# S5 skip term on VectorE after a zero product, reordered front; tail with the last pair's products first, tile 0 summed by VectorE, halves and two store queues

### What is the reference?

```python
n = modulate(rmsnorm(x, p['norm1']), sh1, sc1)            # 384 tokens x 1024, float32
u, q, k, v, g, gate_a, gate_b = jnp.split(n @ p['w_in'], offsets, axis=-1)
# S5 mixer: diagonal complex scan over time, then
y = (jnp.einsum('blgp,gjp->blgj', x_re, c_re) - jnp.einsum('blgp,gjp->blgj', x_im, c_im)
     + d_skip.reshape(S5_GROUPS, S5_GROUP) * uf)          # the last line is the skip term
z = jax.nn.gelu(y)
...
x = x + gt1[:, None, :] * (merged @ p['w_out'])
n2 = modulate(rmsnorm(x, p['norm2']), sh2, sc2)
x = x + gt2[:, None, :] * hmoe(n2, ...)                   # top-2 of 8 experts in one of 4 groups
y = rmsnorm(x, final_norm)
```

### What was edited?

In the front the transposes of x are put in another order around the last part of the adaLN product, and the columns of its first part are copied by two instructions in place of four. The skip term leaves bank T: its first product there is now a zero matrix times data, in fp32r, `u_out` writes D u beside U as it frees the bank, and VectorE adds it to y before ScalarE's gelu. GpSimd's diagonal and ScalarE's 16 copies for it are gone; ScalarE's order of `b_out`, `decays`, `u_out` and the leading parts of a panel changes. In the tail the last pair's rows are the first product of each bank, tile 0's two expert rows are added by VectorE, squares are taken by halves, the last tile's norm is shared by VectorE and ScalarE, and the stores go out from SP's and ScalarE's queues. The core of the diff (semaphores were also renamed and merged):

```diff
+        zero = part_at(Z0, 128)
+        du = [at(2 * PANEL + 3072, NTOK), at(2 * PANEL + 3072 + NTOK, NTOK), modrow[:, 0, 0:NTOK], modrow[:, 2, 0:NTOK]]
...
-            ada_part(3)
             for g in range(2):
                 stream_transposes("xT", x_in, g, 4 + g)
-            for g in range(2, 4):
-                prompt_transposes("xT", x_in, g, (3, 7)[g - 2])
+            ada_part(3)
+            prompt_transposes("xT", x_in, 2, 3)
             adaT(0, 6)
+            prompt_transposes("xT", x_in, 3, 7)
...
-                    pe.wait_ge(S["diag_ready"], 4)
+                    pe.wait_ge(S["zero_ready"], 1)
                 o = turn(("T", a), a)
-                mm(o[:, :], ident, toep[:, 4 * a:4 * a + 4, :].rearrange("p q c -> p (q c)"), start=True, stop=False,
-                   skip_group_check=True)
+                mm(o[:, :], zero, high1_words[:, 0:512], start=True, stop=False, skip_group_check=True)
...
-            for n, bank in enumerate(SUMS):
-                t, hf = n // 2, n % 2
+            def last_rows(t, hf):
+                pe.wait_ge(S["y_copied"], 2 * PAIRS - 1 + hf)
+                mm(ps[SUMS[2 * t + hf]][:, :], lastoh[t], rows2[:, 512 * hf:512 * hf + 512], start=True, stop=False)
+            def other_rows(t, hf):
                 half = slice(512 * hf, 512 * hf + 512)
-                pe.wait_ge(S[f"ys_in{t}"], 16)
-                for k in range(2):
-                    mm(ps[bank][:, :], ident, ys[:, t, k, half], start=k == 0, stop=False)
-                pe.wait_ge(S["y_copied"], 2 * PAIRS - 1 + hf)
-                mm(ps[bank][:, :], lastoh[t], rows2[:, half], start=False, stop=True).then_inc(S["y_summed"], 1)
+                if t == 0:
+                    pe.wait_ge(S["rows_summed"], 1)
+                else:
+                    pe.wait_ge(S[f"ys_in{t}"], 16)
+                for k in range(1 if t == 0 else 2):
+                    ins = mm(ps[SUMS[2 * t + hf]][:, :], ident, ys[:, t, k, half], start=False, stop=t == 0 or k == 1)
+                ins.then_inc(S["y_summed"], 1)
+            for t in range(T):
+                last_rows(t, 0)
+            last_rows(0, 1)
+            other_rows(0, 0)
+            other_rows(0, 1)
+            last_rows(1, 1)
+            for hf in range(2):
+                other_rows(1, hf)
+            last_rows(2, 1)
+            for hf in range(2):
+                other_rows(2, hf)
...
+            for t in range(T - 1):
+                sp.wait_ge(S["yout_ready"], t + 1)
+                sp.dma_start(A["o_y"][t, :, :], yout[:, t, :]).then_inc(S["hf_out"], 16)
+            sp.wait_ge(S["yout_ready"], T)
+            sp.dma_start(A["o_y"][T - 1, :, 0:512], yout[:, T - 1, 0:512]).then_inc(S["hf_out"], 16)
...
+                if m == 0:
+                    o = multiplied(act, ("adaT", 0)).rearrange("p (c v j s) -> p v j c s", c=4, v=2, j=2)
+                    to = scsh[:, 0:2].rearrange("p v (j c) s -> p v j c s", j=2)
+                    for v in range(2):
+                        run(cp(to[:, v], o[:, v, :, :, 0:NCOND]), frees=("adaT", 0) if v else None)
+                    return
...
-                run(cp(stat[:, 60:61], o[:, 0:1]), frees=("u", c))
+                run(A_(du[c], o[:, 0:NTOK], ACT.Copy, scale=vecs[:, V_D + c:V_D + c + 1]), frees=("u", c))
...
-                o = multiplied(act, ("y", a))
-                run(A_(zT[:, a, :], o[:, 0:NTOK], ACT.Gelu_apprx_tanh), "z_ready")
-                run(cp(stat[:, 60:61], o[:, 0:1]), frees=("y", a))
...
+            b_out(3, 8)
             decays(0)
-            b_out(3, 8)
             u_out(2)
-            u_out(3)
             for a in range(4):
                 toep_out(a)
             leading_parts(("in", 2))
+            u_out(3)
...
-                act.wait_ge(S["x3_ready"], t + 1)
-                run(A_(sq3, x2[:, t, :], ACT.Square, accum_out=stat[:, 40 + t:41 + t]), "y3_ssq")
-            for t in range(T):
-                act.wait_ge(S["yout_ready"], t + 1)
-                act.dma_start(A["o_y"][t, :, :], yout[:, t, :]).then_inc(S["hf_out"], 16)
-            act.wait_ge(S["hf_out"], 16 * (T + 1))
+                for hf in range(2):
+                    act.wait_ge(S["x3_ready"], 2 * t + hf + 1)
+                    col = (40, 20)[hf] + t
+                    run(A_(sq3, x2[:, t, 512 * hf:512 * hf + 512], ACT.Square, scale=1.0 / 32.0, accum_out=stat[:, col:col + 1]),
+                        "row_ssq")
+            act.wait_ge(S["last_by_norm"], 1)
+            act.wait_ge(S["row_rstd"], 1 + T + T)
+            run(A_(yout[:, T - 1, 512:D], yout[:, T - 1, 512:D], ACT.Copy, scale=stat[:, 56 + T:57 + T]), "last_half")
+            act.dma_start(A["o_y"][T - 1, :, 512:D], yout[:, T - 1, 512:D]).then_inc(S["hf_out"], 16)
...
+            dve.wait_ge(S["n1_high"], 1)
+            run(tt(zero, high1[:, 0, 0:128], high1[:, 0, 0:128], SUB), "zero_ready")
             lesser_parts(0)
-            dve.wait_ge(S["n1_high"], 1)
...
+            def skip_added(a):
+                o = multiplied(dve, ("y", a))
+                run(tt(zT[:, a, :], du[a], o[:, 0:NTOK], ADD), frees=("y", a))
             states(0)
             lesser_parts(1)
             states(1)
+            skip_added(0)
             states(2)
             lesser_parts(2)
+            skip_added(1)
             states(3)
             lesser_parts(3)
+            skip_added(2)
             lesser_parts(4)
+            skip_added(3)
...
+            def gated(t, hf):
+                n = 2 * t + hf
+                half = slice(512 * hf, 512 * hf + 512)
+                y = ys[:, t, 1 if t == 0 else 0, half]
+                dve.wait_ge(S["y_summed"], n + 1)
+                run(tt(y, ps[SUMS[n]][:, :], gte[:, t // 2, half], MUL))
+                run(tt(x2[:, t, half], x2[:, t, half], y, ADD), "x3_ready")
             def mean_square(t):
-                dve.wait_ge(S["y3_ssq"], t + 1)
-                run(ts(stat[:, 44 + t:45 + t], stat[:, 40 + t:41 + t], 1.0 / D, EPS, MUL, ADD), "y3_ms")
-            for n, bank in enumerate(SUMS):
-                t, hf = n // 2, n % 2
-                half = slice(512 * hf, 512 * hf + 512)
-                dve.wait_ge(S["y_summed"], n + 1)
-                y = ys[:, t, 0, half]
-                run(tt(y, ps[bank][:, :], gte[:, t // 2, half], MUL))
-                if hf and t:
-                    mean_square(t - 1)
-                run(tt(x2[:, t, half], x2[:, t, half], y, ADD), "x3_ready" if hf else None)
-            def normed(t):
-                dve.wait_ge(S["y3_rstd"], t + 1)
-                run(stt(yout[:, t, :], x2[:, t, :], stat[:, 57 + t:58 + t], fnorm, MUL, MUL), "yout_ready")
-            normed(0)
-            mean_square(T - 1)
-            for t in range(1, T):
-                normed(t)
+                dve.wait_ge(S["row_ssq"], 3 * T + 2 * t + 2)
+                run(stt(stat[:, 44 + t:45 + t], stat[:, 40 + t:41 + t], EPS, stat[:, 20 + t:21 + t], ADD, ADD), "row_ms")
+            def normed(t, lo, hi):
+                dve.wait_ge(S["row_rstd"], 1 + T + t + 1)
+                run(stt(yout[:, t, lo:hi], x2[:, t, lo:hi], stat[:, 57 + t:58 + t], fnorm[:, lo:hi], MUL, MUL), "yout_ready")
+            dve.wait_ge(S["ys_in0"], 16)
+            run(tt(ys[:, 0, 0, :], ys[:, 0, 0, :], ys[:, 0, 1, :], ADD), "rows_summed")
+            for hf in range(2):
+                gated(0, hf)
+            gated(1, 0)
+            mean_square(0)
+            gated(1, 1)
+            gated(2, 0)
+            normed(0, 0, D)
+            mean_square(1)
+            gated(2, 1)
+            normed(1, 0, D)
+            mean_square(2)
+            run(tt(yout[:, T - 1, 512:D], x2[:, T - 1, 512:D], fnorm[:, 512:D], MUL), "last_by_norm")
+            normed(2, 0, 512)
...
-            pool.wait_ge(S["ct_ready"], 2)
-            pool.wait_ge(S["skips_ready"], 16)
-            for g in range(2):
-                copied(pool, ("xT", "S", g))
-            for q in range(4):
-                run(tt(toep[:, q::4, :], bc(ident, 1, 4), bc(skips[:, 4 * q:4 * q + 4], 2, 128), MUL), "diag_ready")
```

More of the change, by code:

```diff
@@ L158, in build @@
         vecs = keep(76)
-        skips = keep(NST)
+        keep.next += 11
         DEAD = keep.next
         condT = keep(KD, 32)
+        Z0 = keep.next + 2 * 512 + NTOK
         modrow = keep(3, 512)
@@ L237, in build @@
         high1 = part_at(2 * PANEL, KD, NTOK)
+        high1_words = high1.rearrange("p k n -> p (k n)")
         highT = high1
@@ L316, in build @@
         yout = at(2 * UP, T, D)
-        sq3 = at(2 * UP + T * D, D)
+        sq3 = at(2 * UP + T * D, 512)
         wup = at(0, 2, 2, UP)
@@ L355, in build @@
                  "s0_in0 s0_in1 s0_in2 x2_in ys_in0 ys_in1 ys_in2 y_half cleared "
-                 "silu_c x_ssq x_ms x_rstd xn_ready scales1 scales3 prompt_xT modulated_act modulated_dve first_ready disc_exp expin_ready ang_ready disc_sin rotation_ready zeroed "
```

(58 more changed lines are left out.)

### Where does the old version spend its time?

One profiled execution on the slowest core, in us unless ns is written; L12 is line 12 of the kernel. 1 busy time (PEld: TensorE's weight loads), 2 busy tenths in 40 slices (PEclk: granted clock), 3 DMA queues, 4 the chain that ended last, 5 costly groups with the idle time before them and its releaser, 6 DMA issues.

```text
span 692.7 us, 9042 instructions
## 1 busy us (share of the span) xinstructions
PE 625.3 (90%) x3581; PEld 385.7 (56%) x3581; DVE 296.5 (43%) x431; ACT 201.4 (29%) x397; POOL 114.0 (16%) x144
## 2 busy tenths in 40 slices
PE   1689999999999989999999999889999987978983
PEld 0256788876666767667886787534444432322331
DVE  5799996326316567334594746400000000000025
ACT  5488624332334113012003025032122211212211
POOL 6894000020001321001000001111111111110102
PEclk9999999999999999999999999999999998999997
DMA  8943030379655556764353559999999999999852
GB/s 361 426 181 120 19 120 6 121 277 379 257 193 225 216 200 251 283 264 159 147 219 151 220 236 402 363 394 422 418 422 420 419 421 419 421 419 418 329 196 91
DMA packets 30442, 190.57 MB, mean 275 GB/s; under 512 B 5833, under 2 KB 6477, under 8 KB 15168
## 3 DMA queue, kind: packets, MB, share of 16 engines
q1 hardware_dynamic: 20848, 167.63, 60.7%
q0 software_dynamic: 7968, 18.31, 7.4%
q10 hardware_dynamic: 1584, 4.04, 1.5%
HBM read 183.71 MB, written 16.40 MB: 289 GB/s over the span
## 4 chain that ended last, share of the span: by engine, by line
PE 67%; DMA 17%; SPq 7%; DVE 4%; ACT 3%; issue 2%; POOL 1%; POOLq 0%; DVEq 0%; ACTq 0%
PE bank L532 34%; PE bank L898 8%; DMA weights<-in_p_down 5%; DMA working<-in_p_down 5%; PE bank L928 4%; DMA weights<-in_p_ada 4%; SPq L1065 3%; PE bank L510 2%; PE bank L481 2%; DMA working<-in_p_ada 2%; PE bank L631 2%; PE bank L980 2%; PE bank L541 1%; SPq L1099 1%; PE bank L619 1%
## 5 line engine op out<-in xcount | busy, mean ns | idle before, releaser
L532 PE MATMUL bank<-parts,parts 128*128 128x512 f32 x1080 | 259.1, 398 | 3.7 <-DVE working L1713 2.0
L532 PEld LDWEIGHTS bank<-parts,parts 128*128 128x128 f32 x1080 | 200.3, 188 | 62.4 <-issue 13.6
L1917 DVE TENSOR_TENSOR working<-working,bank 128x256 f32<-128x256 f32 x16 | 6.7, 421 | 196.7 <-ACT working L1400 196.7
L898 PE MATMUL bank<-weights,working 128*64 128x512 f32 x320 | 71.0, 593 | 0.0
L928 PE MATMUL bank<-weights,working 128*64 128x512 f32 x176 | 47.5, 688 | 17.3 <-DMA weights<-in_p_down 13.3
L1619 DVE TENSOR_TENSOR parts<-weights,parts 128x4096 fp32r<-128x4096 f32 (+1 forms) x10 | 40.0, 3998 | 37.5 <-ACT parts L1217 37.3
L898 PEld LDWEIGHTS bank<-weights,working 128*64 128x64 f32 x320 | 24.7, 137 | 43.7 <-issue 43.7
L1419 ACT ACTIVATE working<-bank,working 128x512 f32<-128x512 f32 x32 | 20.4, 684 | 77.7 <-PE bank L928 77.7
L898 PE MATMUL bank<-working 128*64 128x512 f32 x192 | 42.7, 592 | 0.0
L928 PEld LDWEIGHTS bank<-weights,working 128*64 128x64 f32 x176 | 14.7, 157 | 43.0 <-issue 28.8
L1217 ACT CAST parts<-weights 128x4096 fp32r<-128x4096 f32 x9 | 32.6, 3622 | 5.7 <-DMA weights<-in_p_in 3.6
(11 more groups left out here) (298 smaller groups left out, 729.1 us busy)
## 6 DMA issues: line engine op xcount, KB each, us to landing
weights<-in_p_up SPq DMA_DIRECT2D x19, 2048.0 KB, 22.3
weights<-in_p_in SPq DMA_DIRECT2D x11, 2048.0 KB, 9.2
weights<-in_p_down SPq DMA_DIRECT2D x10, 2048.0 KB, 22.5
working<-in_p_up SPq DMA_DIRECT2D x8, 2048.0 KB, 22.8
working<-in_p_ada SPq DMA_DIRECT2D x12, 1024.0 KB, 6.3
working<-in_p_down SPq DMA_DIRECT2D x10, 1024.0 KB, 27.6
weights<-in_p_ada SPq DMA_DIRECT2D x4, 2048.0 KB, 19.0
working<-in_p_up SPq DMA_DIRECT2D x8, 1024.0 KB, 26.3
```

Source lines behind the costliest of these rows:

```text
L532: ins = mm(o[:, :], x[:, k, 128 * t:128 * t + 128], w[:, k, lo:lo + 512], start=k == 0 and n == 0, stop=k == kt - 1 and n == 2)
L898: ins = mm(ps[2 + u][64 * e:64 * e + 64, :], xgT[:, u, k, 64 * e:64 * e + 64], up_places[place][e][:, o_:o_ + 512], start=k == 0, stop=k = ...
```

### How long did it take before?

| | before |
|---|---|
| median of 3 runs (range) | 697.02 us (693.78 to 698.5) |
| the profiled execution: its time / its span | 694.45 us / 692.7 us |
| TensorE busy | 625.3 us (90%) |
| VectorE, ScalarE, GpSimd busy | 296.5, 201.4, 114.0 us |
| DMA | 190.57 MB, mean 275 GB/s |
| chain that ended last | PE 67%, DMA 17%, SP's queue 7%, VectorE 4%, ScalarE 3% |

### What was predicted before the run?

The prediction took chains mostly through TensorE, in the front and the tail, to bound the kernel. From 697.0 us it took 4 us for the front and 4.2 us for the tail: 688.8 us, between 684.5 and 694.5.

### Did it help?

The changed kernel takes 690.55 us (median of 12 runs, 688.89 to 693.6) against 696.94 us before (12 runs, 693.78 to 699.97): a ratio of 0.99 with a 95% interval of 0.9883 to 0.9916, 6.4 us less. The profiled execution took 690.13 us (span 688.3 us) against 694.45 us (span 692.7 us), only 4.4 us less; why the two traces lie closer together than the medians is part of the finding.

A forecast was written before the change was run, and what follows sets the result against it.

The forecast's parts named there:

- The zero product takes one pass of 0.24 us in place of 0.86 us: Front, banks T: each of four zero products takes 0.24 us instead of 0.86 us or a little more, 2.5 us together.
- Transposes moved into the wait for the weights: Front: eight of TensorE's 20 last transposes move into the adaLN weights' wait, four behind the adaLN columns; about 1.0 us.
- Copies of B ahead of the decays: Front, ScalarE: the last transposes of B and the T blocks after them start some 2 us earlier in all.
- The fewer column copies: Front: half the adaLN column copies give some 0.3 us more.
- 4.5 us at the first panel: End of the front: the front's terms together make TensorE's first panel of w_in start 4.5 us sooner.
- 4 us of it reach the expert stream: After the front: the chain is nearly all TensorE until the expert stream, so 4 us of the 4.5 us count.
- The tail's 4.2 us: Tail: 3.3 us from shorter sums, 0.6 us from the last norm by halves and some more from the halved store.
- three of the last pair's products, 2.6 us: Tail, TensorE's sums: three last-pair products are done while the rows load, saving 2.6 us.
- The 1 us set down for VectorE's own sum: Tail: VectorE's own sum costs 1 us, taken off the savings in TensorE's six sums.
- The last norm by halves: Tail, norm of the last tile: taking it by halves gives 0.6 us.
- The halved store: End of the tail: halving the store gives some more, within the tail's 4.2 us in all.
- The way to slower: VectorE, in order, delays three y sums some 2.7 us; with the front's gain lost, 701 us. Slower by over 1%: 0.04.

### Why was the prediction right in the front and wrong in the tail?

The time fell by 6.4 us, 696.94 to 690.55 us, where 688.8 us was predicted, in a range of 684.5 to 694.5 us. The main cause is the front: with the old tail put back, the changed front alone measured 692.22 us, about 4.6 us under the kernel before. Of that the cheap zero product, which opens each of the four banks T in place of the float32 skip term, is the largest piece: with only this product back in float32 the kernel took 692.91 us, 2.4 us more than the changed one. The tail gave 1.7 us, by the step from 692.22 to 690.55 us. The new tail on the old front measured 696.27 beside 697.04 us, 0.8 us and not clear of noise, so its size is known to about a microsecond only.

In the points below, the first panel is the place where TensorE starts the panels of w_in. Its start marks the end of the changed front.

- **The zero product takes one pass of 0.24 us in place of 0.86 us, 2.5 us together: right.** It takes 0.23 us at its first place and 0.43 us at its last, the old one 0.86 and 1.05 us. From the first of these products to the first panel it is 10.77 us in place of 13.27 us, and 13.27 us again when only this is undone. TensorE ran without a gap over this stretch, so that every pass was on the path. The Trainium skill (FP8 and Floating Point Precision, TensorE Precision Notes) says that true float32 takes four passes through the array. This trace agrees at the first place, where 0.86 us against 0.23 us is 3.7 times; at the last it is 2.4 times.
- **Transposes moved into the wait for the weights, 1.0 us: right.** With only the old order back the first panel came 1.0 us later (75.04 against 74.01 us) and the kernel took 691.66 us, 1.1 us more.
- **Copies of B ahead of the decays: right in kind.** From the end of the last u products to the first bank T TensorE needed 3.06 us before (60.25 to 63.31 us), with 0.48 us of waiting for ScalarE's copies (the timeline of before: start, length, line, operation, and in brackets the idle time ahead of it):

```profile
62.03 1.28 PE L481 MATMUL bank<-working,weights 128*128 128x128 f32 x8 [0.48 <-ACT working L1252]
```

  It needs 2.44 us after, without a wait: 0.6 us, read from the two traces and not tried alone. The fewer column copies, set down for 0.3 us, moved the start of the u products by 0.1 us (38.05 us before, 37.95 us in the changed kernel with the old order).
- **4.5 us at the first panel: nearly right, but hidden in the two profiled runs,** which show 2.57 us. The pieces above are 1.1, 0.6 and 2.5 us. Against them, TensorE's lower clock fell on the u products in the trace after (12.25 us) and not in the one before (10.56 us). In a run of the new front in which the u products had the full clock, that of the changed kernel with three products of constants added ahead of them, the first panel started at 72.30 us, 4.3 us ahead of the old front's 76.58 us.
- **4 us of it reach the expert stream: right in the times (4.6 us), with one piece given back in the trace.** The lead of the trace, 2.57 us at the first panel, is 2.56 us at 144 us, falls to 1.8 us at 173 us where TensorE waits 1.03 us in place of 0.28 us for an adaLN load, and is 1.67 us when the first expert pair starts (440.91 against 442.58 us). In the run with the three added products, where the clock cost the u products nothing, the 4.3 us at the first panel are 3.9 us there (438.58 against 442.51 us by the timelines). From there to the second products of the last pair it took 218.5 to 220.3 us in all eight traces, so that the lead at the end can differ by up to 1.8 us from run to run.
- **The tail's 4.2 us: wrong, it is 1.7 us.** The step that failed is that three of the last pair's products, 2.6 us, would be done while the rows load. TensorE was not idle there: it still had the last pair's second products to do (line 928), and the sums (line 980) began 0.40 us after them. This is its timeline before:

```profile
662.26 3.65 PE L928 MATMUL bank<-weights,working 128*64 128x512 f32 x16 [0.56 <-issue]
666.31 1.96 PE L980 MATMUL bank<-weights,working 128*128 128x512 f32 x4 [0.40 <-DMA weights<-expert_rows]
```

  There was 0.40 us to fill and not 2.6. What came is the two products that VectorE took over, 1.7 us, and the 0.4 us: from the end of the last pair's products to the last sum 16.1 us before, 13.9 us after. Of these 2.2 us the store at the end gave 0.45 us back. The 1 us set down for VectorE's own sum did not arise; it ran from 664.06 to 665.29 us, while TensorE did the last pair's rows until 666.9 us.
- **The last norm by halves, 0.6 us: came to nothing.** It ends 6.3 us after the last sum in both kernels. Shorter squares and norms were used up by VectorE, which takes up the last sum 1.36 us after it is ready because it norms tile 0 first, and finds the last mean square 0.55 us late because it norms tile 1 first. With these two norms cut to 8 columns the last norm ended 4.8 us after the last sum, and the kernel took 689.45 us.
- **The halved store: 0.45 us lost and none won.** From the end of the last norm to the end of the span it is 4.8 us after and 4.4 us before. The stores of the output (tensor written and read, queue, count, size of each, median us from issue to landing) say why the half size did not help; this is before:

```profile
out_o_y<-weights ACTq DMA_DIRECT2D x3, 512.0 KB, 2.7
```

and this after:

```profile
out_o_y<-weights ACTq DMA_DIRECT2D x1, 256.0 KB, 2.5
out_o_y<-weights SPq DMA_DIRECT2D x1, 256.0 KB, 2.7
```

  The later of the two halves lands as late as the whole did. From the issue of the last store to the end of the span it is 4.8 us after (683.5 to 688.3 us) and 4.3 us before (688.4 to 692.7 us), so that the loss lies behind the landing. What takes it there is left open.
- **The way to slower, VectorE standing before two scans for y: did not come.** The four y sums start at 94.49, 109.77, 123.24 and 142.30 us in place of 97.06, 112.33, 125.80 and 144.86 us: the lead of the first panel, unchanged.

So the sum, 8.2 us, was 1.8 us too large: the tail was 2.5 us too large, and the front, with about 4.6 us in place of 4, made good a part of that by chance.

### What carries over to other kernels?

Before counting work as hidden in a wait, read the idle time of the engine itself ahead of that work: a load that takes 5 us on the chain left only 0.4 us to fill here, because the engine had other work until then. When a tail is handed to an engine that works in order, look at what stands ahead of the last tile's work there: the norms of finished tiles cost it 1.5 us here. Putting them behind the last tile's work suggests itself, but no run tried that. And compare two single traces only after their granted clock has been compared stretch by stretch; here that alone hid 1.7 us of gain.

### What did the runs show of the hardware?

TensorE's granted clock fell to its lower level between 26 and 44 us in every trace, at a place that differs from run to run. In the eight traces it lay at 26 to 30 us in two (u products 10.4 to 10.6 us), on the u products at 37 to 42 us in five (12.1 to 12.25 us), and in one at 30 to 35 us and again on the u products. Single microseconds inside a stretch show 0.50, that is 1.2 of 2.4 GHz, or 1.00. On the changed kernel's u products the row reads 0.50 after TensorE had been idle for 2.47 us:

```profile
38.00:39.00 1.00, 1.00 (x3) 0.52 (x2) 0.97 (x2) 0.97 (x2) 1.00 (x1) 0.50 1.12 475
```

In the kernel before TensorE had been idle for 3.15 us ahead of the same products and kept the full clock on them; there the clock had fallen and risen again at 26 to 30 us. The kernel with products of constants in that idle time and the one with the old order of transposes did not decide what places the fall.

Ahead of 26 us the rows of the clock read 1.00 in all eight traces, but the durations do not bear that out. In the changed kernel the first two groups of sixteen adaLN products took 3.64 us each and the third 1.92 us:

```profile
15.22 3.64 PE L497 MATMUL bank<-weights,working 128*32 128x512 f32 x16 [15.22 <-DMA weights<-in_p_ada]
20.02 3.64 PE L497 MATMUL bank<-weights,working 128*32 128x512 f32 x16 [1.16 <-DMA weights<-in_p_ada]
24.91 1.92 PE L497 MATMUL bank<-weights,working 128*32 128x512 f32 x16 [1.25 <-DMA weights<-in_p_ada]
```

Sixteen such products took 3.43 us where a row does show the lower level (at 30.63 us, in the kernel before with the new tail). In the kernel before, the second group already took 1.92 us. So the granted clock is best read beside the duration of products of one form. These slow products were followed by a wait for weights in every trace.

The Trainium skill (TensorE: Matmul & The Clock Gate, Part 1: The HAM clock gate) gives the gate two states, 1.2 and 2.4 GHz, and says that one kernel shows a different number of slow products at its start from run to run. Both agree with these traces: 0.50 and 1.00, and with the same old front one group of sixteen slow products at the start in one trace and two in another. With the later fall it makes single runs of the front differ by up to 4.0 us: the same old front started its first panel at 76.58 us in one trace and at 80.61 us in another.
